# Attention output computed transposed, with softmax denominators from a matmul with ones

### What is the reference?

```python
def diff_attn_block(q, k, v, lam):              # 4 heads, 2 score maps each
    s = jnp.einsum('bqhmd,bkhmd->bhmqk', q, k) * (DH_DIFF ** -0.5)     # DH_DIFF = 64
    p = jax.nn.softmax(s, axis=-1)
    a = p[:, :, 0] - lam * p[:, :, 1]
    return jnp.einsum('bhqk,bkhe->bqhe', a, v)                        # v: 128 wide

def gqa_block(q, k, v):                          # 8 query heads on 2 key/value heads
    s = jnp.einsum('bqngd,bknd->bngqk', q, k) * (DH_GQA ** -0.5)       # DH_GQA = 64
    p = jax.nn.softmax(s, axis=-1)
    return jnp.einsum('bngqk,bknd->bqngd', p, v)

def mixer_output(o_diff, o_gqa, subln_g, lam_init, w_out):
    o_diff = rmsnorm(o_diff, subln_g) * (1.0 - lam_init)
    o = jnp.concatenate([o_diff, o_gqa], axis=-1)
    return o @ w_out
```

### Which lines change?

The matmul that forms the output now takes V as weights and PT as the moving operand, 512 queries at a time, so its result has the 128 output features on partitions and queries on the free axis. A second matmul with a 128x128 block of ones as weights gives the denominator of every query, the same on all partitions. A unit always has two maps or heads (`subs`), each with two banks (output and denominator), so a grouped-query group is two units. V loses its column of ones; the grouped-query V is stored twice side by side (128 wide). At the end of a unit VectorE takes the reciprocal of the denominators and multiplies. The RMS norm of the differential heads squares on ScalarE, sums over partitions with an f32 matmul with ones, and takes the power -0.5 as Exp(-0.5 Ln(x)) on ScalarE. The result goes to OT directly, and the transposes in `out_proj` are gone.

```diff
-    VD = sb("VD", [128, NT, 4, 130], BF16)
-    VG = sb("VG", [128, NT, 2, 66], BF16)
-    OM = sb("OM", [128, NT, D], BF16)
+    VD = sb("VD", [128, NT, 4, 128], BF16)
+    VG = sb("VG", [128, NT, 2, 128], BF16)
+    ONESB = sb("ONESB", [128, 128], BF16)
+    ONESF = sb("ONESF", [128, 128])
...
-    def attn_unit(kind, u, q0, nq, ktiles, tt0):
+    def attn_unit(kind, u, subs, q0, nq, ktiles):
...
         def emit_pv(nn):
-            ki, sx = steps[nn]
+            ki, j = steps[nn]
             kfn, kkeys, v_ap, vkeys = ktiles[ki]
             slot = info[nn]
-            for qs in range(nqs):
-                bank = 4 + qs
-                st = bank not in started
-                started.add(bank)
-                P.op("pe", (lambda e, qs=qs, bank=bank, st=st:
-                            mm(e, PSB[bank][:, sx * w:sx * w + wv], PT[:, slot, qs * 128:(qs + 1) * 128], v_ap,
-                               start=st, stop=(ki == nk - 1), skip_group_check=True)),
-                     reads=[("PT", slot)] + list(vkeys), writes=[PK(bank)])
+            P.op("pe", (lambda e: mm(e, PSB[4 + 2 * j][:, 0:nq], v_ap, PT[:, slot, 0:nq], start=(ki == 0), stop=(ki == nk - 1))),
+                 reads=[("PT", slot)] + list(vkeys), writes=[PK(4 + 2 * j)])
+            P.op("pe", (lambda e: mm(e, PSB[5 + 2 * j][:, 0:nq], ONESB[:, :], PT[:, slot, 0:nq], start=(ki == 0), stop=(ki == nk - 1))),
+                 reads=[("PT", slot), "ONESB"], writes=[PK(5 + 2 * j)])
...
+        for j in range(2):
+            P.op("dve", (lambda e, j=j: e.reciprocal(ON[:, 2, 0:nq], PSB[5 + 2 * j][:, 0:nq])), reads=[PK(5 + 2 * j)], writes=[("ON", 2)])
+            if kind == "diff":
+                P.op("dve", (lambda e, j=j: e.tensor_tensor(out=ON[:, j, 0:nq], in0=PSB[4 + 2 * j][:, 0:nq], in1=ON[:, 2, 0:nq], op=ALU.mult)),
+                     reads=[PK(4 + 2 * j), ("ON", 2)], writes=[("ON", j)])
+            else:
+                hq = 4 * u + subs[j]
+                r0, chunk = 64 * (hq % 2), 4 + hq // 2
+                P.op("dve", (lambda e, j=j, r0=r0, chunk=chunk: e.tensor_tensor(
+                    out=OT[r0:r0 + 64, chunk, q0:q0 + nq], in0=PSB[4 + 2 * j][r0:r0 + 64, 0:nq], in1=ON[r0:r0 + 64, 2, 0:nq], op=ALU.mult)),
+                     reads=[PK(4 + 2 * j), ("ON", 2)], writes=[("OT", chunk)])
         if kind == "gqa":
...
             return
...
+        P.op("dve", lambda e: e.scalar_tensor_tensor(out=ON[:, 0, 0:nq], in0=ON[:, 1, 0:nq], scalar=NLAM, in1=ON[:, 0, 0:nq],
+                                                     op0=ALU.mult, op1=ALU.add),
+             reads=[("ON", 0), ("ON", 1), "NLAM"], writes=[("ON", 0)])
+        P.op("act", lambda e: e.activation(ON[:, 2, 0:nq], ON[:, 0, 0:nq], AF.Square), reads=[("ON", 0)], writes=[("ON", 2)])
+        P.op("pe", lambda e: mm(e, PSB[5][:, 0:nq], ONESF[:, :], ON[:, 2, 0:nq]), reads=[("ON", 2), "ONESF"], writes=[PK(5)])
+        P.op("act", lambda e: e.activation(ON[:, 1, 0:nq], PSB[5][:, 0:nq], AF.Ln, scale=1.0 / 128, bias=EPSC[:, 0:1]),
+             reads=[PK(5), "EPSC"], writes=[("ON", 1)])
+        P.op("act", lambda e: e.activation(ON[:, 1, 0:nq], ON[:, 1, 0:nq], AF.Exp, scale=-0.5), reads=[("ON", 1)], writes=[("ON", 1)])
+        P.op("dve", lambda e: e.scalar_tensor_tensor(out=OT[:, u, q0:q0 + nq], in0=ON[:, 0, 0:nq], scalar=SGC[:, 0:1], in1=ON[:, 1, 0:nq],
+                                                     op0=ALU.mult, op1=ALU.mult),
+             reads=[("ON", 0), ("ON", 1), "SGC"], writes=[("OT", u)])
...
     def attn_sample():
-        for kind, units in (("diff", range(4)), ("gqa", range(2))):
+        units = [("diff", h, (0, 1)) for h in range(4)] + [("gqa", n, (2 * gp, 2 * gp + 1)) for n in range(2) for gp in range(2)]
...
     def out_proj():
-        transposes_bf(OT, "OT", lambda t, c: OM[:, t, c * 128:(c + 1) * 128], [("OM", t) for t in range(NT)], 8, 0)
```

More of the change, by code:

```diff
@@ L200, in build_nc @@
     s_kt = dscr("s_kt", [5, 128, NKEYS])
-    s_vd = dscr("s_vd", [4, 128, NKT, 130])
-    s_vg = dscr("s_vg", [2, 128, NKT, 66])
+    s_vd = dscr("s_vd", [4, 128, NKT, 128])
+    s_vg = dscr("s_vg", [2, 128, NKT, 128])
     s_x1 = dscr("s_x1", [OWN_TOK, D], F32)
@@ L220, in build_nc @@
     KT = sb("KT", [128, 5, ST], BF16)
-    VD = sb("VD", [128, NT, 4, 130], BF16)
-    VG = sb("VG", [128, NT, 2, 66], BF16)
-    OM = sb("OM", [128, NT, D], BF16)
+    VD = sb("VD", [128, NT, 4, 128], BF16)
+    VG = sb("VG", [128, NT, 2, 128], BF16)
+    ONESB = sb("ONESB", [128, 128], BF16)
+    ONESF = sb("ONESF", [128, 128])
+    SGC = sb("SGC", [128, 1])
+    EPSC = sb("EPSC", [128, 1])
     OT = sb("OT", [128, 8, ST], BF16)
@@ L246, in build_nc @@
     ON = sb("ON", [128, 3, 512])
-    MB = sb("MB", [2, 2, 512])
-    BAB = sb("BAB", [2, 2, 512])
+    MB = sb("MB", [2, 2, 256])
+    BAB = sb("BAB", [2, 2, 256])
     R0 = XN[:, 0:2, :].rearrange("p a (b n) -> p (a b) n", n=512)
@@ L256, in build_nc @@
     KVS_K = [ARENA[:, i * 2304:(i + 1) * 2304] for i in range(2)]
-    KVS_V = [ARENA[:, 4608 + i * 2340: 4608 + (i + 1) * 2340] for i in range(2)]
-    PT = ARENA[:, 9288:9288 + 4 * 512].rearrange("p (b n) -> p b n", n=512)
+    KVS_V = [ARENA[:, 4608 + i * 2304: 4608 + (i + 1) * 2304] for i in range(2)]
+    PT = ARENA[:, 9216:9216 + 4 * 512].rearrange("p (b n) -> p b n", n=512)
     ARENAK = [("HID", j) for j in range(NJ)]
@@ L321, in build_nc @@
     P.op("pool", lambda e: e.memset(NEGH[:, :], -0.5), writes=["NEGH"])
-    P.op("pool", lambda e: e.memset(VD[:, :, :, 128:130], 1.0), writes=["VD1"])
-    P.op("pool", lambda e: e.memset(VG[:, :, :, 64:66], 1.0), writes=["VG1"])
+    P.op("pool", lambda e: e.memset(ONESB[:, :], 1.0), writes=["ONESB"])
+    P.op("pool", lambda e: e.memset(ONESF[:, :], 1.0), writes=["ONESF"])
+    P.op("pool", lambda e: e.memset(EPSC[:, :], EPS), writes=["EPSC"])
+    ld(SGC[:, :], subln.rearrange("a d -> d a"), ["SGC"])
+    P.op("dve", lambda e: e.tensor_scalar(SGC[:, :], SGC[:, :], 1.0 - LAM_INIT, None, ALU.mult), reads=["SGC"], writes=["SGC"])
     P.op("pe", lambda e: e.transpose(PSB[0][:, 0:40], SPR[:, :], IDF[0:40, 0:40]),
@@ L565, in mix_kv @@
                 P.op("act", (lambda e, t=t: e.activation(R1[:, t, :], PSB[4 + t], AF.Copy)), reads=[PK(4 + t)], writes=R1K)
-                P.op("dve", (lambda e, t=t: e.tensor_copy(VD[:, t, :, 0:128], R1[:, t, :].rearrange("p (h d) -> p h d", d=128))),
-                     reads=R1K + ["VD1"], writes=["VD"])
-            else:
-                P.op("dve", (lambda e, t=t: e.tensor_copy(VD[:, t, :, 0:128], PSB[4 + t].rearrange("p (h d) -> p h d", d=128))),
-                     reads=[PK(4 + t), "VD1"], writes=["VD"])
+                P.op("dve", (lambda e, t=t: e.tensor_copy(VD[:, t, :, :], R1[:, t, :].rearrange("p (h d) -> p h d", d=128))),
+                     reads=R1K, writes=["VD"])
+            else:
+                P.op("dve", (lambda e, t=t: e.tensor_copy(VD[:, t, :, :], PSB[4 + t].rearrange("p (h d) -> p h d", d=128))),
+                     reads=[PK(4 + t)], writes=["VD"])
         if not sample:
@@ L583, in mix_kv @@
                 P.op("act", (lambda e, t=t: e.activation(QB[:, t, 0:128], R0[:, t, 0:128], AF.Copy)), reads=R0K, writes=["QB"])
-            P.op("dve", (lambda e, t=t: e.tensor_copy(VG[:, t, :, 0:64], R0[:, t, 128:256].rearrange("p (h d) -> p h d", d=64))),
-                 reads=R0K + ["VG1"], writes=["VG"])
+            P.op("dve", (lambda e, t=t: e.tensor_copy(VG[:, t, :, :].rearrange("p n (r d) -> p n r d", r=2),
+                                                      R0[:, t, 128:256].rearrange("p (h d) -> p h d", d=64).unsqueeze(2).broadcast_to([128, 2, 2, 64]))),
+                 reads=R0K, writes=["VG"])
         if not sample:
@@ L601, in build_nc @@
     p_i = [0]
-    def attn_unit(kind, u, q0, nq, ktiles, tt0):
[L604 to L608, removed]
+    def attn_unit(kind, u, subs, q0, nq, ktiles):
         nk = len(ktiles)
-        steps = [(ki, sx) for ki in range(nk) for sx in range(nsub)]
+        steps = [(ki, j) for ki in range(nk) for j in range(2)]
         info = {}
@@ L614, in emit_qk @@
         def emit_qk(nn):
-            ki, sx = steps[nn]
+            ki, j = steps[nn]
             kfn, kkeys, v_ap, vkeys = ktiles[ki]
             if kind == "diff":
-                r0, chunk = 64 * sx, u
+                r0, chunk = 64 * subs[j], u
             else:
-                r0, chunk = 64 * u, 4 + sx
+                r0, chunk = 64 * u, 4 + subs[j]
             sbk = s_i[0] % 4
@@ L627, in emit_qk @@
             P.op("act", (lambda e: e.activation(PT[:, slot, 0:nq], PSB[sbk][:, 0:nq], AF.Exp, scale=0.125)),
-                 reads=[PK(sbk)], writes=[("PT", slot)] + ([("HID", j) for j in (18, 19, 20, 21)] if nn == 0 else []))
+                 reads=[PK(sbk)], writes=[("PT", slot)] + ([("HID", jj) for jj in (18, 19, 20, 21)] if nn == 0 else []))
             info[nn] = slot
         def emit_pv(nn):
-            ki, sx = steps[nn]
+            ki, j = steps[nn]
```

(65 more changed lines are left out.)

### Where does the old version spend its time?

One profiled execution on the slowest core, in us unless ns is written; L12 is line 12 of the kernel. 1 busy time (PEld: TensorE's weight loads), 2 busy tenths in 40 slices (PEclk: granted clock), 3 DMA queues, 4 the chain that ended last, 5 costly groups with the idle time before them and its releaser, 6 DMA issues.

```text
span 6744.9 us, 70968 instructions; the slowest of 8 cores (6670.0 to 6744.9 us)
## 1 busy us (share of the span) xinstructions
PE 5025.5 (75%) x24223; PEld 2212.5 (33%) x24223; DVE 1212.0 (18%) x2170; ACT 2062.7 (31%) x3464; POOL 158.4 (2%) x146
## 2 busy tenths in 40 slices
PE   3572677648656765865669998699986999869998
PEld 1131233323323332332323333233332333323333
DVE  0011322312222222212220002200022000220002
ACT  0011211311111111111135661356613566135661
POOL 1001000000000000000000000000000000000000
PEclk7786678779878887987855559555595555955559
DMA  9789232243333323333300002100021000310003
GB/s 157 177 180 128 67 117 99 83 127 106 100 100 113 105 87 105 118 103 110 116 28 29 17 31 96 63 29 17 31 97 62 29 17 31 101 57 29 17 31 103
DMA packets 311381, 541.84 MB, mean 80 GB/s; under 512 B 54706, under 2 KB 253818, under 8 KB 282362
## 3 DMA queue, kind: packets, MB, share of 16 engines
q1 hardware_dynamic: 213354, 457.68, 21.0%
q0 software_dynamic: 53616, 41.42, 5.6%
q10 hardware_dynamic: 44064, 38.20, 1.8%
HBM read 540.46 MB, written 79.61 MB: 92 GB/s over the span
## 4 chain that ended last, share of the span: by engine, by line
PE 67%; DMA 12%; DVE 8%; ACT 5%; issue 4%; another core or an unknown queue 2%; POOL 1%; DVEq 0%; ACTq 0%; SPq 0%; POOLq 0%
PE PSA L272 65%; DMA s_vd<-VD 3%; DMA XN<-w_ada 3%; ACT XN L416 2%; ACT JUNK L412 1%; DVE HT L424 1%; DMA BR<-s_dn 1%; PE PSA L421 1%; DVE RT L430 1%; POOL SM L407 1%; DMA s_gu<-w_ff_gu 1%; DVE RT L491 1%; DMA ARENA<-s_vd 1%; PE PSA L471 1%
## 5 line engine op out<-in xcount | busy, mean ns | idle before, releaser
L627 ACT ACTIVATE ARENA<-PSA 128x512 bf16<-128x512 f32 (+1 forms) x2432 | 1408.9, 586 | 1015.6 <-PE PSA L272 901.1
L272 PE MATMUL PSA<-QT,ARENA 64*128 64x512 bf16 x2304 | 1372.1, 607 | 1.4 <-ACT QT L473 1.4
L272 PE MATMUL PSA<-HT,AR 128*128 128x512 bf16 x5632 | 1235.1, 383 | 4.6 <-DVE HT L424 4.6
L272 PE MATMUL PSA<-ARENA 128*128 128x129 bf16 (+1 forms) x9216 | 1161.5, 276 | 94.0 <-ACT ARENA L627 87.8
L272 PEld LDWEIGHTS PSA<-ARENA 128*128 128x128 bf16 x9216 | 680.4, 127 | 1079.3 <-issue 1079.3
L272 PEld LDWEIGHTS PSA<-HT,AR 128*128 128x128 bf16 x5632 | 553.7, 98 | 682.2 <-issue 62.6
L421 PE MATMUL PSA<-IDF,XN 128*128 128x128 f32 x960 | 230.5, 387 | 734.0 <-ACT XN L416 706.6
L272 PE MATMUL PSA<-BR,ARENA 128*128 128x512 bf16 x2816 | 665.9, 396 | 74.5 <-DVE RT L430 54.0
L452 ACT ACTIVATE SG<-PSA 128x512 f32<-128x512 f32 x352 | 210.1, 597 | 1053.8 <-PE PSA L272 1053.7
L412 ACT ACTIVATE JUNK<-X 128x1024 bf16<-128x1024 f32 x120 | 126.8, 1056 | 1295.6 <-DVE X L433 584.3
L471 PE MATMUL PSA<-IDB,QB 128*128 128x128 bf16 x412 | 51.6, 291 | 511.0 <-DVE QB L498 178.4
(11 more groups left out here) (88 smaller groups left out, 1534.7 us busy)
## 6 DMA issues: line engine op xcount, KB each, us to landing
AR<-s_gu SPq DMA_DIRECT2D x176, 1024.0 KB, 5.2
BR<-s_dn SPq DMA_DIRECT2D x352, 256.0 KB, 2.8
XN<-w_ada SPq DMA_DIRECT2D x36, 1024.0 KB, 6.3
AR<-s_in SPq DMA_DIRECT2D x32, 1024.0 KB, 7.5
ARENA<-s_kt SPq DMA_DIRECT2D x48, 576.0 KB, 3.7
s_gu<-w_ff_gu POOLq DMA_DIRECT2D x44, 512.0 KB, 44.0
ARENA<-s_vd SPq DMA_DIRECT2D x32, 585.0 KB, 4.7
X<-xs SPq DMA_DIRECT2D x8, 2048.0 KB, 7.7
```

What stands on the lines that cost most here:

```text
L272: return e.matmul(out, lhsT, rhs, start=start, stop=stop, **kw)
L627: P.op("act", (lambda e: e.activation(PT[:, slot, 0:nq], PSB[sbk][:, 0:nq], AF.Exp, scale=0.125)), reads=[PK(sbk)], writes=[("PT", slot)] ...
```

### How fast was the old version?

| what | value |
|---|---|
| time, median of 3 runs | 6826.97 us (6826.17 to 6854.18) |
| the profiled execution's own time | 6746.5 us |
| its span on the slowest core (core 3) | 6744.9 us |
| mean granted TensorE clock, core 3 | 0.695 of 2.4 GHz |
| TensorE busy | 5025.5 us (75%) |
| ScalarE busy | 2062.7 us (31%) |
| VectorE busy | 1212.0 us (18%) |
| score matmuls of 64x512 (x2304) | 1372.1 us, mean 607 ns |
| matmuls of PT with V (x9216) | 1161.5 us, mean 276 ns |
| Exp of the attention (x2432) | 1408.9 us, mean 586 ns |
| table loads of ScalarE (x15) | 1283 ns each |
| transposes into QT, KT and OT (x412) | 51.6 us |

### What was predicted before the run?

TensorE was taken to set the time in the sample attention. Terms of −690 + 210 + 45 + 130 + 140 + 40 − 35 made −160 us, hence 6665 us, range 6350 to 7060 us.

### What happened to the run time?

Change in run time: +18.5%.

The changed kernel is slower: 8137.09 us (median of 8 runs) against 6826.57 us (10 runs). The ratio is 1.1853 with a 95% interval of 1.1771 to 1.1936. In some executions of either kernel the cores of one die or of both run at a lower clock and take a few per cent longer; the ratio leaves these out and compares about 8000 us (7973.5 to 8025.05) with some 6750, but the profiled execution of the kernel after (8157.6 us) is one of them, so only its attention is read here. On the two cores used, 3 and 6, the granted clock in the attention has only the two levels 0.50 (1.2 GHz) and 1.00 (2.4 GHz).

What follows compares the result with a forecast made beforehand.

Steps and rivals of the forecast that it cites:

- That step of the prediction: Sample attention: the new stream of three 512-column matmuls a step earns 2.4 GHz, 1520 us in all, about 690 us less.
- The size of a step: Sample attention: three matmuls take 0.64 us, with overhead 0.66 us; at 1.2 GHz three times 427 ns, 1.28 us.
- Ends of the units: Reciprocals of 512 elements stall TensorE 13 us per differential and 9 per grouped-query unit, against shorter gaps before: +210 us.
- More keys to load: Key loads for the attention: eight more halves of keys to load, +45 us.
- The two prompt attentions: The prompt's 32 short units (24 before) pay the reciprocals at half length: +140 us.
- Switching tables for Ln: Switching between Exp and Ln tables: +40 us.
- The transposes that went: The removed transposes of the output give back 35 us.
- Regaining the clock: The clock falls in each stall and must be regained, 64 stretches at 2 us: +130 us.
- The strongest way to the other side: Clock stays at 1.2 GHz, steps take 1.28 us, stream 740 us longer, kernel near 8000 us; slower by over 0.5%: 0.28.
- the floor of a step: Sample attention: Exp takes 0.60 us, and the new step of 0.66 us lies just above it.

### Why was the prediction wrong?

I forecast 6665 us, a gain of some 160 us; the kernel after took about 8000 us against some 6750, and the loss was clear. In what follows a step is one key tile and one map or head (a score matmul, an Exp, and the matmuls that form the output), a unit is 72 steps and its normalization, and the ones matmul is the new one that gives the denominators.

**What decided it.** The change raises the columns that TensorE streams for the output of a step to 1024 (V and ones, 512 each), from four times 129 in a differential step and four times 65 in a grouped-query one. I said that this costs nothing because the stream of 512-column matmuls would raise the clock to 2.4 GHz, as the output projection does right after the attention, where one takes 214 ns. That step of the prediction failed. The stream stayed at 1.2 GHz in most units, and a step took 1.505 us against 1.085 (differential) and 0.87 (grouped-query) before. Over 1152 steps of each kind the growth is some 1210 us; of the 32 units on a core five (core 3) or three (core 6, the slowest) ran at 2.4 GHz and gave back 45 us each; and TensorE idled 245 us in the four sample attentions of core 3 in place of 93. That adds up to about the 1138 and 1229 us by which the sample attentions of cores 3 and 6 grew. With the ones matmul only for the first key tile of each map or head, the kernel took 7082 us in place of about 8000 and a step 1.08 us: the third matmul at the low clock is the main cause, some 920 of the 1250 us lost.

**Why the clock stayed down.** The matmuls I compared with fill all 128 rows; the score matmul of both kernels fills 64. With the scores on 128 rows (so that each is the sum of two products) and nothing else changed in columns or order, the clock was 0.92 in the attention, a step 0.64 us, and the kernel took 6317 us. With all three matmuls on 64 rows, and no gaps left, it was 0.50 throughout, at 1.28 us a step. With full rows and the gaps put back by a tiny 64-row matmul, it was 0.93, and the kernel took 6799 us. The kernel before, given scores on 128 rows, ran its attention at 0.95. So it is the rows that the large matmuls fill, and neither the gaps nor the stalls nor the other cores. As it stands, the kernel before showed the same: TensorE busy, 64-row scores, 0.50 in all four attentions.

The Trainium skill ("TensorE: Matmul & The Clock Gate", Part 1: The HAM clock gate) says that the default state is throttled and activity releases the throttle. The trace agrees for full-row streams (0.50 rising to 1.00 behind the attention); it does not for the half-row stream, busy all the time at 0.50, which that section does not tell apart. The measurement decides.

**The size of a step.** I put a step at 3 x 0.213 + 0.02 = 0.66 us, or 1.28 us at 1.2 GHz. The two changes a step between 64 and 128 rows add about 0.1 us each at either clock: 1.505 and 0.86 us measured. With all matmuls on 128 rows a step took 0.64 us, and with all on 64 rows 1.28 us. The overhead could have been read beforehand: the distance of 1.085 us in the old timeline is 0.427 + 4 x 0.1075 us of columns plus 0.23 us. The grouped-query step before, which I read as 0.83 us from a count of matmuls in a window, is 0.87 us from one Exp to the next.

The Trainium skill ("TensorE: Matmul & The Clock Gate", Part 2, Step-by-step: what each phase is for) says weight loads are pulled ahead of running matmuls when row groups don't conflict or the load goes to the background buffer. The trace agrees where two full-row matmuls follow each other (the load starts 0.01 us after the first); behind a 64-row score matmul the load for the 128-row V matmul starts only 0.54 us after the score matmul's start.

**The other terms.**
- Ends of the units: +210 us forecast, 152 us more idle time of TensorE in the sample attentions measured. A reciprocal of 512 elements was put at 3.3 to 4.1 us and took 3.36. A differential unit's end: 13 us forecast, 13.95 measured; a grouped-query unit's: 9 forecast, 3.00 + 2.71 us measured, since the first accumulator is free after the first reciprocal and its matmuls go on in between.
- More keys to load: +45 us forecast for eight halves. It was sixteen (64 loads of K in place of 48), and no matmul of the sample attentions waited for one by the profile.
- The two prompt attentions: +140 forecast, 54 to 124 us each, +139 measured. I had put all of it down to the reciprocals; with copies in their place 75 us went, so that the number was met partly by luck.
- Switching tables for Ln: +40 forecast, none measured; both kernels load ScalarE's tables 15 times.
- The transposes that went: −35 forecast. They are 192 (25.4 us of TensorE, with 26.1 us of ScalarE's copies), and not the 412 of Q and K in the table of the profile before, which the kernel after has too. Outside the attentions the changed kernel with the ones matmul only once took 4242 us on its slowest core and the kernel before 4320.
- Regaining the clock (+130) had nothing to act on where the clock never rose. But stalls matter in another way: with copies in place of the reciprocals VectorE saves 256 us and the kernel about 500, as nine of the slowest core's 32 units ran in the high clock in place of three.

**The strongest way to the other side** that I named was the clock staying at 1.2 GHz, with a kernel near 8000 us, and it is what happened; I had given 0.28 to any slower outcome. Its mechanism was right and its time came out partly by luck: the step was 0.22 us longer than it said, some 500 us in all, and against that stood the units in the high clock, the shorter ends of the grouped-query units and the terms that were nothing.

**Would it have gained at the high clock?** Not with full-row scores in both layouts: there the old layout took 5671 us and the new one 6317 us. At 2.4 GHz the new step is bound by TensorE at 0.64 us, the old one by Exp at 0.48 to 0.49 us, and the reciprocals of 512 elements remain. I had taken the 0.60 us of a single Exp as the floor of a step; ten in a row took 5.47 us. With 64-row scores no run held a whole attention of either layout at the high clock.

### What carries over to other kernels?

Before counting on the fast clock for a new stream, look in the profile for a stream whose matmuls fill as many rows as yours, not only as many columns: here the same three matmuls mostly took 1.505 us a step with half-filled scores, and 0.64 us with full ones, and putting the scores on all rows took 1080 us off the kernel before and 1680 off the kernel after. Those scores were sums of two products, so this shows what full rows are worth and not how to get them. A denominator taken from an extra column of the V matmul costs one column per 128 queries and a reciprocal of 4 to 16 elements; taken from a ones matmul it costs a whole matmul per key tile and a reciprocal of 512 replicated elements, so it needs a reason to pay for both.

### What did the runs show of the hardware that I had not expected?

- A stream can keep a clock that it does not earn. The kernel after ran most units at 0.50 (24.67 us busy of 25), but a few at 1.00 from start to end with the same instructions, where the clock was already up when the unit's first V matmul ran. At a unit's end the last six matmuls, all of 128 rows, follow each other without a score matmul, and the clock rises briefly there (0.57 in a window of 25 us that holds such an end) before it falls in the stall. Over the eight cores 26 of 256 units ran at 1.00 throughout: the second, third or fourth differential unit of an attention, never a first one and never a grouped-query one. With copies in place of the reciprocals it was 88 of 256, 73 of them grouped-query units, so the length of the stall matters. Why the clock survived in one unit and not in the next of the same kind was not tested.
- Moving from a 64-row to a 128-row matmul or back left about 0.1 us of weight load uncovered, at both clocks; a stream of 64-row matmuls alone had no such gap (1.28 us for three).
- VectorE's reciprocal grows by 6.3 ns per element and partition: (3359 − 1756) / 256. A copy of the same tiles took 0.69 and 0.42 us.
- A single Exp of 128x512 shows 0.60 us, but back to back a new one starts every 0.48 to 0.49 us, and ten took 5.36 to 5.47 us from the first start to the last end.
